# Hybrid decoder step: the output-gate tiles of the input projection move into the last attention step

## The chip, the cores and the metric

The kernel runs on one core of a Trainium2 chip. The metric is the device time of one execution in microseconds (us). TensorE does the matmuls, VectorE (DVE in the rows), ScalarE (ACT) and GpSimd (POOL) the elementwise work, and SyncE (SP) and ScalarE issue the transfers.

## What is computed

One layer of a decoder for a prompt of 1024 tokens and 8 decode rows. Cut to what matters:

```python
h = rms_norm(x, norm_mix)
fq, fk, fv, ff, gq, gk, gv, ga, gb, gz = split(h @ w_in)          # the input projection
fox = softmax_attention(fq, fk, fv, ff)                            # 8 heads, prompt causal, decode over pages
cq, ck, cv = silu(causal_conv4(gq, gk, gv))                        # per head of 128 channels, 4 heads
o = gated_delta_rule(l2norm(cq), l2norm(ck), cv, ga, gb)           # the recurrence
o = rms_norm(o) * silu(gz)                                         # gz is the output gate
x = x + concat(fox, o) @ w_out
x = x + (silu(conv3(h2 @ W_gate)) * (h2 @ W_up)) @ w_down          # h2 = rms_norm(x)
```

All of it is float32. A product of two matrices is made of three matmuls on rounded operands (high x high, high x low, low x high).

## The kernel before, in words

Four blocks follow each other, with a barrier of all engines between them: norm and gates, attention (`fox`), recurrence (`gdn`) and the dense part (`dense`). The change lies in the attention block, and in what it hands to the recurrence.

**Tiles and pieces.** The input projection has 28 tiles of 128 channels: v, k and q of four pairs of attention heads, and gq, gk, gv and gz of four recurrence heads. A tile has three pieces of 344 tokens; a piece is 24 matmuls (`Tiles.project`, L773) into one of two PSUM banks, which ScalarE empties. Pieces, the sums of squares and the turned convolution tail take the two banks in turn, in an order that `ring_counts` (L708) writes down ahead of time. The weights of a tile are loaded by ScalarE's queue into one raw buffer, rounded to the high half by ScalarE (`split`, L762) and made into the low half by GpSimd (`split_lo`, L769), two tiles ahead of their use.

**Steps and slots.** Attention runs in four steps, one for each pair of heads; a step has a prologue (slot -1) and eight slots, one for each block of 128 queries. Slot i issues on TensorE the scores of block i+1 (L1026), a projection piece, the values of block i-1 (L1055), the second part of the scores of i+1, then the turned probabilities of both heads (L1041), with further pieces between them. In step j the kernel also projects recurrence head j and, for the next step, attention pair j+1. VectorE takes in a slot the score rounds (L1417, L1426), the decode scores (L1446 to L1455), the copies of the turned probabilities (L1437), the sums of the value pages (L1473, L1475), and in slots 1, 2 and 4 the three further taps of a convolution (L1525). GpSimd weights the value pages (L1374) and makes the low halves. Each engine works through its own list in order and waits on semaphores.

**Where pieces stand.** A table gives the place of each piece in a step:

```python
PIECE_PLACE = ((-1, "a"), (-1, "b"), (0, "a"), (0, "b"), (1, "a"), (1, "b"), (2, "a"), (2, "b"), (3, "a"), (3, "b"),
               (4, "a"), (4, "b"), (5, "a"), (5, "b"), (5, "c"), (6, "a"), (6, "b"), (6, "c"), (7, "a"), (7, "b"), (7, "c"))
```

Steps 0 to 2 have seven tiles (gq, gk, gv, gz of head j, then v, k, q of pair j+1), 21 pieces in all places. Step 3 has four tiles: its last piece stands at 4b, and slots 5 to 7 of step 3 have none. GpSimd makes the low half of a tile in slots 0, 1, 3, 4, 5, 6 and 7 (`SPLIT_AT`). The gate tile goes into the second convolution buffer `ext[:, 1]`, gets its SiLU in slot 5 (L1327) and is stored to the scratch of the head (`store`, L1257).

**What the block hands on.** The recurrence works on heads in two pairs. The loads of the first pair (14 transfers of about 0.5 MB, `load_first_pair` of SP, L957 to L969) go into memory that the normalised input occupied, so they wait for the last piece of the projection, and, on SP's list, stand behind the value pages of the last decode row. SP then waits for the stores of mixed heads and decode rows, and the barrier follows. ScalarE ends with the key store of the last head, the store of the mixed heads (L1250), the exponentials of the decode rows and their store (L1254).

Of the kernel before, what the change touches and what calls it, by code (L numbers as in the profile page):

```python
# [30 lines left out]
TOK = SEQ + DEC  # L31
GRP = TOK // 3
# [641 lines left out]
NTILES = 28  # L674


def tile_of(kind, j):

    if kind in FOX_COL:
        return FOX_KINDS.index(kind) if j == 0 else 7 * j + FOX_KINDS.index(kind)  # L680
    return 3 + 7 * j + GDN_KINDS.index(kind)


def kind_of(n):
    if n < 3:
        return FOX_KINDS[n], 0
    j, i = divmod(n - 3, 7)
    return (GDN_KINDS[i], j) if i < 4 else (FOX_KINDS[i - 4], j + 1)


PIECE_PLACE = ((-1, "a"), (-1, "b"), (0, "a"), (0, "b"), (1, "a"), (1, "b"), (2, "a"), (2, "b"), (3, "a"), (3, "b"),
               (4, "a"), (4, "b"), (5, "a"), (5, "b"), (5, "c"), (6, "a"), (6, "b"), (6, "c"), (7, "a"), (7, "b"), (7, "c"))
# [6 lines left out]
def piece_places():  # L699

    pieces = {}
    for j in range(STEPS):
        for k, (slot, pos) in enumerate(PIECE_PLACE):
            n = 3 + 7 * j + k // NG
            if n < NTILES:
                pieces.setdefault((j, slot, pos), []).append((n, k % NG))
    return pieces
# [119 lines left out]
def fox(nc, t, v, tiles, front, first):  # L827

    with ExitStack() as scope:
# [23 lines left out]
        mix_out = conv[:, 2, 0:SEQ]  # L853
        kv_dec = sb("kv_dec", [DEC, 2, P])
# [64 lines left out]
        def _(sp):  # L919
# [2016 lines left out]
```

## Time and profile before

| | |
|---|---|
| median of 3 runs | 1741.84 us (1739.07 to 1745.44) |
| profiled execution, its own time | 1741.76 us |
| its span | 1740.2 us |
| TensorE busy | 1578.2 us, 91% |
| VectorE busy | 944.7 us, 54% |
| ScalarE busy | 663.8 us, 38% |
| GpSimd busy | 474.9 us, 27% |
| attention block, first transposes of step 0 to the first operation of the recurrence | 106.40 to 656.89 us |

The profile is one execution taken by the hardware profiler. A busy share is an average over stages with different limits; what a stage is bound by is read from the idle time ahead of its instructions and from who ended it. The granted clock of TensorE is given as a share of 2.4 GHz; it has two levels, 0.5 and 1. The turn of a step is seen in the trace by the eight transposes of v (L1073), at 106.40, 235.81, 371.85 and 510.75 us.

### The profile page before, as it was taken

The numbers are of one execution on the slowest core, as the hardware profiler recorded it, in microseconds if no ns is written. First come the engines' busy times: TensorE is split into PE (matmuls) and PEld (weight loads), VectorE is DVE, ScalarE is ACT, GpSimd is POOL, SyncE is SP. The second block draws the span as 40 slices with busy tenths as digits, with TensorE's granted clock in tenths as the row PEclk, the third lists the DMA queues.
The fourth block names the chain that finished last, engine by engine and source line by source line (L and its number), as shares of the span: only waits on it lengthen the run. The fifth ranks groups of instructions, "written<-read, shape, count | busy, mean of one in ns | idle before, by whom it ended". The sixth has DMA issues, their size and how long they took to land. (4 is left out here: it accounts for less than half of the span.)

```text
span 1740.2 us, 29659 instructions
## 1 busy us (share of the span) xinstructions
PE 1578.2 (91%) x10543; PEld 1486.1 (85%) x10543; DVE 944.7 (54%) x1696; ACT 663.8 (38%) x1051; POOL 474.9 (27%) x295
## 2 busy tenths in 40 slices
PE   6998898999899653788799999999999999999997
PEld 6987797787787533777699999999999999999997
DVE  4637749648747857554465444444444446344344
ACT  4424633733553542243443322222222223344444
POOL 3223234223223103040112122222222215344441
PEclk9899999998999866686899999999999999999999
DMA  5343443444344274213153211111111112211112
GB/s 160 90 122 107 126 147 110 123 136 126 90 150 122 73 239 156 99 54 124 30 195 98 62 48 40 44 48 48 48 48 37 48 48 79 85 43 55 44 61 98
DMA packets 223456, 159.39 MB, mean 92 GB/s; under 512 B 32417, under 2 KB 211521, under 8 KB 222416
## 3 DMA queue, kind: packets, MB, share of 16 engines
q1 hardware_dynamic: 177772, 121.26, 22.8%
q10 hardware_dynamic: 45064, 36.68, 6.7%
q8 instruction: 61, 1.00, 0.2%
q14 instruction: 47, 0.39, 0.1%
q0 software_dynamic: 512, 0.07, 0.1%
HBM read 123.68 MB, written 34.46 MB: 91 GB/s over the span
## 5 line engine op out<-in xcount | busy, mean ns | idle before, releaser
L217 PE MATMUL ps<-x_hi,w_hi 128*128 128x344 f32 x1584 | 508.3, 321 | 1.1 <-issue 1.1
L218 PE MATMUL ps<-x_lo,w_hi 128*128 128x344 f32 x1584 | 505.6, 319 | 0.0
L219 PE MATMUL ps<-x_hi,w_lo 128*128 128x344 f32 x1584 | 505.6, 319 | 0.0
L217 PEld LDWEIGHTS ps<-x_hi,w_hi 128*128 128x128 f32 x1584 | 297.7, 188 | 3.0 <-issue 1.4
L219 PEld LDWEIGHTS ps<-x_hi,w_lo 128*128 128x128 f32 x1584 | 298.0, 188 | 0.0
L218 PEld LDWEIGHTS ps<-x_lo,w_hi 128*128 128x128 f32 x1584 | 297.3, 188 | 0.1
L217 PE MATMUL ps<-h_hi,wm_hi 128*128 128x344 f32 x672 | 225.0, 335 | 2.6 <-ACT sqr L1193 1.4
L218 PE MATMUL ps<-h_lo,wm_hi 128*128 128x344 f32 x672 | 216.3, 322 | 0.0
L219 PE MATMUL ps<-h_hi,wm_lo 128*128 128x344 f32 x672 | 215.9, 321 | 0.0
L2526 POOL TENSOR_TENSOR w_lo<-w_raw,w_hi 128x1024 fp32r<-128x1024 f32 x42 | 109.9, 2618 | 371.4 <-ACT w_hi L2694 371.4
L2873 DVE TENSOR_TENSOR x_lo<-ffn_act,x_hi 128x2064 fp32r<-128x2064 f32 x36 | 87.1, 2421 | 122.5 <-ACT x_hi L2749 122.4
L217 PEld LDWEIGHTS ps<-h_hi,wm_hi 128*128 128x128 f32 x672 | 128.3, 191 | 27.3 <-issue 20.4
L2530 POOL TENSOR_TENSOR w_lo<-w_raw,w_hi 128x512 fp32r<-128x512 f32 x44 | 112.0, 2553 | 134.7 <-ACT w_hi L2736 134.7
L2694 ACT ACTIVATE w_hi<-w_raw 128x1024 fp32r<-128x1024 f32 x44 | 46.7, 1061 | 262.0 <-PE ps L219 262.0
L771 POOL TENSOR_TENSOR wm_lo<-wm_raw,wm_hi 128x1024 fp32r<-128x1024 f32 x28 | 70.9, 2533 | 260.0 <-ACT wm_hi L767 260.0
L2835 DVE TENSOR_TENSOR gate_ext<-ps,sums 128x344 f32<-128x344 f32 (+1 forms) x66 | 33.7, 514 | 190.3 <-PE ps L219 190.3
L218 PEld LDWEIGHTS ps<-h_lo,wm_hi 128*128 128x128 f32 x672 | 127.9, 190 | 0.5
L219 PEld LDWEIGHTS ps<-h_hi,wm_lo 128*128 128x128 f32 x672 | 127.8, 190 | 0.0
L2749 ACT ACTIVATE x_hi<-ffn_act 128x2064 fp32r<-128x2064 f32 x36 | 69.4, 1930 | 117.6 <-PE ps L219 117.6
L2846 DVE SCALAR_TENSOR_TENSOR sums<-gate_ext,fconv_f,sums 128x1048 f32<-128x1048 f32 x44 | 99.6, 2264 | 3.3
L1374 POOL TENSOR_TENSOR v_past<-v_past,fox_small 128x1024 f32<-128x1024 f32 x30 | 63.4, 2115 | 101.4 <-DMA v_past<-in_cache_v 101.4
L217 PE MATMUL ps<-mix_hi,w_hi 128*128 128x344 f32 x192 | 62.5, 326 | 10.0 <-DVE mix_lo L2803 10.0
(434 smaller groups left out, 2563.2 us busy)
## 6 DMA issues: line engine op xcount, KB each, us to landing
w_raw<-in_w_up SPq DMA_DIRECT2D x44, 512.0 KB, 3.8
k_past<-in_cache_k SPq DMA_DIRECT2D x256, 64.0 KB, 1.9
v_past<-in_cache_v SPq DMA_DIRECT2D x256, 64.0 KB, 2.0
wm_raw<-in_w_in ACTq DMA_DIRECT2D x28, 512.0 KB, 4.2
w_raw<-in_w_down SPq DMA_DIRECT2D x44, 256.0 KB, 2.8
gdn_scratch<-conv ACTq DMA_DIRECT2D x12, 528.0 KB, 4.6
xT<-x_scratch SPq DMA_DIRECT2D x1, 4128.0 KB, 13.0
x_scratch<-xT SPq DMA_DIRECT2D x8, 516.0 KB
```

The lines of the kernel that those rows point to most:

```text
L217: pe.matmul(out, w_hi, a_hi, start=first, stop=False)
L218: pe.matmul(out, w_hi, a_lo, start=False, stop=False)
L219: return pe.matmul(out, w_lo, a_hi, start=False, stop=last)
L771: pool.tensor_tensor(self.w_lo[:, n % 2], self.w_raw[:], self.w_hi[:, n % 2].bitcast(F32), ALU.subtract).then_inc(self.w_split_lo, 1)
L1374: pool.tensor_tensor(vb, vb, probs.unsqueeze(2).broadcast_to([P, 2 * PAGES, FD]), ALU.mult).then_inc(v_weighed.sem, 1)
L2526: pool.tensor_tensor(w_lo[:, i], w_raw[:, i], w_hi[:, i].bitcast(F32), ALU.subtract).then_inc(wu_lo, 1)
L2530: pool.tensor_tensor(unit_slot(w_lo, n), unit_slot(w_raw, n), unit_slot(w_hi, n).bitcast(F32), ALU.subtract).then_inc(wd_lo, 1)
L2694: act.activation(w_hi[:, i], w_raw[:, i], ACT.Copy).then_inc(wu_hi, 1)
L2749: act.activation(v.hi[:, slot:slot + 2], act_t[:, 2 * u:2 * u + 2], ACT.Copy).then_inc(rot_hi, 1)
L2835: ins = dve.tensor_tensor(gate[:, FTAPS - 1 + a:FTAPS - 1 + a + n], ps[:, g, 0:n], rstd[:, a:a + n], ALU.mult)
L2846: ins = dve.scalar_tensor_tensor(out=y, in0=gate[:, i:i + FCONV], scalar=par[:, i:i + 1], in1=y, op0=ALU.mult, op1=ALU.add)
L2873: dve.tensor_tensor(v.lo[:, slot:slot + 2], act_t[:, 2 * u:2 * u + 2], v.hi[:, slot:slot + 2].bitcast(F32), ALU.subtract).then_inc(rot_lo, 1)
```

## The change

The four gate tiles become the last four of the 28. Steps 0 to 2 have six tiles (gq, gk, gv, then v, k, q of the next pair), in 18 places: 3b, 5b and 5c are left out. Step 3 has gq, gk, gv and then gz of all four heads, in all 21 places. The gate of head 0 is evacuated into `vT`, of head 1 into `ext[:, 1]`, of head 2 into `ext[:, 0]`, of head 3 into `vT` again, once the store of head 0's gate is done. The gate of head 0 gets its SiLU and store in slot 5 of step 3, the other three behind the prologue that follows step 3. GpSimd makes the low half of tile n+2 in the slot where the third piece of tile n stands. The loads of the first pair are put in another order, and the two gate loads wait for the stores of all four gates.

```diff
-        return FOX_KINDS.index(kind) if j == 0 else 7 * j + FOX_KINDS.index(kind)
-    return 3 + 7 * j + GDN_KINDS.index(kind)
+        return 6 * j + FOX_KINDS.index(kind)
+    return FIRST_Z + j if kind == "gz" else 3 + 6 * j + GDN_KINDS.index(kind)
...
+GDN_PLACES = ((-1, "a"), (-1, "b"), (0, "a"), (0, "b"), (1, "a"), (1, "b"), (2, "a"), (2, "b"), (3, "a"))
+FOX_PLACES = ((4, "a"), (4, "b"), (5, "a"), (6, "a"), (6, "b"), (6, "c"), (7, "a"), (7, "b"), (7, "c"))
+Z_PLACES = ((3, "b"), (4, "a"), (4, "b"), (5, "a"), (5, "b"), (5, "c"), (6, "a"), (6, "b"), (6, "c"), (7, "a"), (7, "b"), (7, "c"))
...
+        z_rows = [vT[:], ext[:, 1, TAPS - 1:TAPS - 1 + TOK], ext[:, 0, TAPS - 1:TAPS - 1 + TOK], vT[:]]
...
-                for c in y_stored:
+                for c in y_stored[0:3]:
                     need(sp, c, PAIR, 0)
                 for h in range(PAIR):
...
                     sp.dma_start(first.qkv[h][:, 1], v.gdn_dram[h, 1]).then_inc(first.k_loaded[h], 16)
+                for h in range(PAIR):
                     sp.dma_start(first.qkv[h][:, 2], v.gdn_dram[h, 2]).then_inc(first.v_loaded[h], 16)
+                    sp.dma_start(first.qkv[h][:, 0], v.gdn_dram[h, 0]).then_inc(first.q_loaded[h], 16)
                 for h in range(PAIR):
-                    sp.dma_start(first.qkv[h][:, 0], v.gdn_dram[h, 0]).then_inc(first.q_loaded[h], 16)
                     sp.dma_start(blocks(first.s_dec[h]), t["state_gdn"][0, :, h:h + 1].rearrange("b a k e -> k (b a) e")).then_inc(first.s_loaded[h], 16)
+                need(sp, y_stored[3], STEPS, 0)
+                for h in range(PAIR):
                     sp.dma_start(first.z_silu[h], v.gdn_dram[h, 3][:, 0:TOK]).then_inc(first.z_loaded[h], 16)
...
-                    if y == 1:
-                        need(act, y_stored[3], j, 0)
-                    if y >= 2:
-                        need(act, conv_done, j, y - 1)
+                    if y == 2:
+                        need(act, conv_done, j, 1)
+                    if y == 3 and j in (1, 2):
+                        need(act, conv_done, STEPS - 1, j + 1)
...
+                    if y == 3 and j == 3:
+                        need(act, y_stored[3], 1, 0)
...
+            def silu_z(h):
+                act.activation(z_rows[h], z_rows[h], ACT.Silu).then_inc(z_done.sem, 1)
+
+            def store_z(h):
+                need(act, z_done, h, 1)
+                store(h, 3, z_rows[h])
...
                 prologue(j)
+                if j == STEPS:
+                    act.drain()
+                    for h in range(1, GH):
+                        silu_z(h)
+                    for h in range(1, GH):
+                        store_z(h)
...
-            SPLIT_AT = {0: 5, 1: 6, 3: 7, 4: 8, 5: 9, 6: 10, 7: 11}
...
-                    if j < STEPS and i in SPLIT_AT and SPLIT_AT[i] + 7 * j < NTILES:
-                        tiles.split_lo(pool, SPLIT_AT[i] + 7 * j)
+                    for pos in "abc":
+                        for tile, g in PIECES.get((j, i, pos), ()):
+                            if g == NG - 1 and tile + 2 < NTILES:
+                                tiles.split_lo(pool, tile + 2)
```

**ScalarE in slot 5 of step 2.** A row that reads `vT<-ps` empties one piece, `wm_hi` rounds a tile's weights, `probT` empties turned probabilities, `prob` is the exponential of scores, `conv_tail_rows` empties the convolution tail. Before:

```order
L800 ACTIVATE vT<-ps 128x344
L1228 ACTIVATE mix<-ps 128x128
L1222 ACTIVATE probT<-ps 128x512
L1216 ACTIVATE prob,fox_small<-prob,fox_small 128x896
L800 ACTIVATE vT<-ps 128x344
L760 DMA wm_raw<-in_w_in 128x8x128
L1222 ACTIVATE probT<-ps 128x512
L1216 ACTIVATE prob,fox_small<-prob,fox_small 128x896
L800 ACTIVATE vT<-ps 128x344
L767 ACTIVATE wm_hi<-wm_raw 128x1024
L1204 ACTIVATE conv_tail_rows<-ps 11x384
```

Now:

```order
L802 ACTIVATE vT<-ps 128x344
L769 ACTIVATE wm_hi<-wm_raw 128x1024
L1241 ACTIVATE mix<-ps 128x128
L1235 ACTIVATE probT<-ps 128x512
L1229 ACTIVATE prob,fox_small<-prob,fox_small 128x896
L1235 ACTIVATE probT<-ps 128x512
L1229 ACTIVATE prob,fox_small<-prob,fox_small 128x896
L1217 ACTIVATE conv_tail_rows<-ps 11x384
```

The two pieces at 5b and 5c are gone from between the turned probabilities and the tail; the piece at 5a has become the third of its tile, so the rounding of weights (and GpSimd's low half behind it) stands at the beginning of the slot, ahead of `mix` and the first `probT`. The activation of the gate later in the slot is gone too.

**ScalarE at the end of the block.** `mix<-ps` is the last block of values, `gdn_scratch<-conv` the key store of the last head, `mix_scratch` the stores of the mixed heads and of the decode rows, `fox_small` the exponentials. Before:

```order
L1228 ACTIVATE mix<-ps 128x128
L1257 DMA gdn_scratch<-conv 128x1056
L1250 DMA mix_scratch<-conv 128x1024
L1266 ACTIVATE fox_small<-fox_small 128x32
L1254 DMA mix_scratch<-fox_small 128x8
```

Now:

```order
L1241 ACTIVATE mix<-ps 128x128
L1270 DMA gdn_scratch<-conv 128x1056
L1273 ACT_TABLE_LOAD
L1273 ACTIVATE gdn_ext<-gdn_ext 128x1032 x2
L1273 ACTIVATE vT<-vT 128x1032
L1270 DMA gdn_scratch<-gdn_ext 128x1032 x2
L1270 DMA gdn_scratch<-vT 128x1032
L1263 DMA mix_scratch<-conv 128x1024
L1286 ACT_TABLE_LOAD
L1286 ACTIVATE fox_small<-fox_small 128x32
L1267 DMA mix_scratch<-fox_small 128x8
```

Three gate activations with their table load and three gate stores stand between the key store and the store of the mixed heads, and a further table load ahead of the exponentials.

**SP at the end of the block.** `gate_scratch` are the gate rows, `gdn_scratch` k, v, q (1056 wide) and the output gate (1032 wide), `in_state_gdn` the decode states. The last six rows before:

```order
L967 DMA g_ahead<-gdn_scratch 128x1056
L968 DMA g_ahead<-in_state_gdn 128x8x128
L969 DMA g_ahead<-gdn_scratch 128x1032
L967 DMA g_ahead<-gdn_scratch 128x1056
L968 DMA g_ahead<-in_state_gdn 128x8x128
L969 DMA g_ahead<-gdn_scratch 128x1032
```

All of the loads now:

```order
L966 DMA g_ahead<-gate_scratch 128x1024
L967 DMA g_ahead<-gate_scratch 128x1024
L968 DMA g_ahead<-gdn_scratch 128x1056
L966 DMA g_ahead<-gate_scratch 128x1024
L967 DMA g_ahead<-gate_scratch 128x1024
L968 DMA g_ahead<-gdn_scratch 128x1056
L970 DMA g_ahead<-gdn_scratch 128x1056
L971 DMA g_ahead<-gdn_scratch 128x1056
L970 DMA g_ahead<-gdn_scratch 128x1056
L971 DMA g_ahead<-gdn_scratch 128x1056
L973 DMA g_ahead<-in_state_gdn 128x8x128 x2
L976 DMA g_ahead<-gdn_scratch 128x1032 x2
```

The gate loads of both heads have moved behind all others; the wait for the stores of all four gates stands ahead of them.

## Rows read from the trace of the kernel before

**Rows 1.** The profile's page, part 1: busy time, share of the span and instructions per engine.

```profile
PE 1578.2 (91%) x10543; PEld 1486.1 (85%) x10543; DVE 944.7 (54%) x1696; ACT 663.8 (38%) x1051; POOL 474.9 (27%) x295
```

**Rows 2.** Windows: stretch and length, busy time (instructions) by engine, granted clock, DMA share, GB/s.

```profile
180.48:235.81 55.33, 50.82 (x357) 44.59 (x357) 31.45 (x62) 32.13 (x52) 16.22 (x7) 1.00 0.47 140
...
455.20:510.75 55.55, 50.78 (x356) 44.58 (x356) 31.34 (x62) 32.40 (x52) 16.09 (x7) 1.00 0.46 140
...
510.75:592.82 82.07, 75.16 (x491) 64.54 (x488) 60.93 (x133) 32.05 (x71) 26.47 (x18) 0.96 0.35 101
...
592.82:632.32 39.50, 21.64 (x148) 13.77 (x149) 30.59 (x61) 26.40 (x42) 4.53 (x3) 0.76 0.39 118
...
632.32:656.89 24.57, 10.96 (x51) 7.63 (x47) 9.07 (x25) 0.51 (x2) 0.50 (x1) 0.50 1.00 340
```

**Rows 3.** Windows, the same columns: one projection piece, 5b of step 2.

```profile
471.44:475.30 3.86, 3.86 (x28) 3.79 (x27) 2.14 (x4) 1.62 (x3) 0.00 (x0) 1.00 0.21 63
```

**Rows 4.** Timeline of TensorE, slot 5 of step 2: start, length, operation, [idle before <- whom].

```profile
460.82 1.31 PE L1055 MATMUL ps<-probT,v_nat 128*64 128x128 f32 x20
...
463.48 0.92 PE L1026 MATMUL ps<-kT,qT 64*128 64x384 f32 x4 [1.35 <-DVE fox_small L1417]
...
470.84 0.85 PE L1041 MATMUL ps<-ident,prob 128*128 128x128 f32 x6 [1.85 <-DVE probT L1437]
...
475.71 1.13 PE L1026 MATMUL ps<-kT,qT 64*128 64x512 f32 x4
```

**Rows 5.** Timeline of VectorE, slots 4 to 6 of step 2.

```profile
454.67 7.54 DVE L1525 SCALAR_TENSOR_TENSOR conv<-gdn_ext,fox_small,conv 128x1056 f32<-128x1056 f32 x3
...
477.06 0.69 DVE L1417 CUSTOM_DVE_ANT_0 prob<-ps,ck_row 128x512 f32<-128x512 f32 x1 [3.40 <-PE ps L1026]
```

**Rows 6.** Timeline of TensorE, slots 5 and 6 of step 3.

```profile
598.18 0.92 PE L1026 MATMUL ps<-kT,qT 64*128 64x384 f32 x4 [2.99 <-DVE fox_small L1417]
...
605.88 1.51 PE L1041 MATMUL ps<-ident,prob 128*128 128x128 f32 x6 [5.81 <-DVE probT L1437]
...
607.96 2.05 PE L1026 MATMUL ps<-kT,qT 64*128 64x512 f32 x4
```

**Rows 7.** Timeline of VectorE, slots 0 and 1 of step 2.

```profile
395.31 1.75 DVE L1450 SCALAR_TENSOR_TENSOR fox_small<-fox_small 128x16 f32<-128x16 f32 x1
...
406.14 0.18 DVE L1450 SCALAR_TENSOR_TENSOR fox_small<-fox_small 128x16 f32<-128x16 f32 x1
```

**Rows 8.** Windows: a stretch of slots 5 and 6 of step 3.

```profile
599.60:609.90 10.30, 4.49 (x16) 2.13 (x14) 8.19 (x19) 3.60 (x7) 1.90 (x1) 0.50 0.17 44
```

**Rows 9.** Timeline of GpSimd, slot 4 of step 2.

```profile
455.06 3.15 POOL L771 TENSOR_TENSOR wm_lo<-wm_raw,wm_hi 128x1024 fp32r<-128x1024 f32 x1 [13.23 <-ACT wm_hi L767]
```

**Rows 10.** Timeline of VectorE, slot 4 of step 3.

```profile
592.80 4.11 DVE L1525 SCALAR_TENSOR_TENSOR conv<-gdn_ext,fox_small,conv 128x1056 f32<-128x1056 f32 x3
```

**Rows 11.** Timeline of VectorE, slot 3 of step 0.

```profile
173.12 0.35 DVE L1417 CUSTOM_DVE_ANT_0 prob<-ps,ck_row,fox_small 128x128 f32<-128x128 f32 x1 [4.28 <-PE ps L1026]
```

**Rows 12.** Timeline of ScalarE, end of step 3 and of the block.

```profile
613.02 1.05 ACT L1327 ACTIVATE gdn_ext<-gdn_ext 128x1032 f32<-128x1032 f32 x1
...
641.94 0.33 ACTq L1250 DMA_DIRECT2D mix_scratch<-conv  x1
```

**Rows 13.** Timeline of SP, the loads of the first pair.

```profile
632.32 0.33 SPq L962 DMA_DIRECT2D g_ahead<-gate_scratch  x1
...
649.94 2.53 SPq L969 DMA_DIRECT2D g_ahead<-gdn_scratch  x1
```

**Rows 14.** DMA issues from 611 to 649 us: count, KB each, median us to landing.

```profile
gdn_scratch<-gdn_ext ACTq DMA_DIRECT2D x1, 516.0 KB, 4.1
...
mix_scratch<-conv ACTq DMA_DIRECT2D x1, 512.0 KB, 8.3
...
mix_scratch<-fox_small ACTq DMA_DIRECT2D x1, 4.0 KB, 6.4
```

**Rows 15.** Timeline of VectorE, the first operation of the recurrence block.

```profile
656.89 0.18 DVE L2158 COPY g_small<-dec_gates 128x16 f32<-128x16 f32 x1 [8.09 <-PEq L153]
```

More of the change, by code:

```diff
@@ L674 @@
 NTILES = 28
+FIRST_Z = NTILES - GH
 def tile_of(kind, j):
     if kind in FOX_COL:
-        return FOX_KINDS.index(kind) if j == 0 else 7 * j + FOX_KINDS.index(kind)
-    return 3 + 7 * j + GDN_KINDS.index(kind)
+        return 6 * j + FOX_KINDS.index(kind)
+    return FIRST_Z + j if kind == "gz" else 3 + 6 * j + GDN_KINDS.index(kind)
 def kind_of(n):
@@ L686, in kind_of @@
         return FOX_KINDS[n], 0
[L687 to L692, printed above, removed]
+    if n >= FIRST_Z:
+        return "gz", n - FIRST_Z
+    j, i = divmod(n - 3, 6)
+    return (GDN_KINDS[i], j) if i < 3 else (FOX_KINDS[i - 3], j + 1)
+GDN_PLACES = ((-1, "a"), (-1, "b"), (0, "a"), (0, "b"), (1, "a"), (1, "b"), (2, "a"), (2, "b"), (3, "a"))
+FOX_PLACES = ((4, "a"), (4, "b"), (5, "a"), (6, "a"), (6, "b"), (6, "c"), (7, "a"), (7, "b"), (7, "c"))
+Z_PLACES = ((3, "b"), (4, "a"), (4, "b"), (5, "a"), (5, "b"), (5, "c"), (6, "a"), (6, "b"), (6, "c"), (7, "a"), (7, "b"), (7, "c"))
 EARLY_PIECES = 9
@@ L702, in piece_places @@
     for j in range(STEPS):
[L703 to L706, printed above, removed]
+        for k, (slot, pos) in enumerate(GDN_PLACES + (FOX_PLACES if j < STEPS - 1 else Z_PLACES)):
+            pieces.setdefault((j, slot, pos), []).append((3 + 6 * j + k // NG, k % NG))
     return pieces
@@ L900, in fox @@
         y_stored = [count(f"gdn_stored{y}", 16) for y in range(4)]
+        z_done = count("z_silu", 1)
         ext_zeroed = v.mixer_sem("m_ext_zeroed")
@@ L1159, in evacuate_gdn @@
                         need(act, conv_done, j, 0)
-                    if y == 1:
-                        need(act, y_stored[3], j, 0)
-                    if y >= 2:
-                        need(act, conv_done, j, y - 1)
+                    if y == 2:
+                        need(act, conv_done, j, 1)
+                    if y == 3 and j in (1, 2):
+                        need(act, conv_done, STEPS - 1, j + 1)
+                    if y == 3 and j == 0:
+                        need(act, nat_turned, STEPS - 1, 1)
+                        need(act, dec_cols, STEPS - 1, 1)
+                        need(act, self_done, STEPS - 1, 1)
+                    if y == 3 and j == 3:
+                        need(act, y_stored[3], 1, 0)
                 src, a, e = ps[:, ring_bank(r), 0:GRP], g * GRP, ext[:, y % 2]
                 if y == 3:
-                    act.activation(e[:, TAPS - 1 + a:TAPS - 1 + a + GRP], src, ACT.Copy).then_inc(piece_out, 1)
+                    act.activation(z_rows[j][:, a:a + GRP], src, ACT.Copy).then_inc(piece_out, 1)
                 else:
@@ L1325, in slot @@
                     act.activation(conv[:, 2], conv[:, 2], ACT.Silu).then_inc(conv_silu.sem, 1)
-                    z = ext[:, 1, TAPS - 1:TAPS - 1 + TOK]
-                    act.activation(z, z, ACT.Silu).then_inc(conv_silu.sem, 1)
+                    if j == STEPS - 1:
+                        silu_z(0)
                     square(j, 1)
-                    need(act, conv_silu, j, 2)
+                    need(act, conv_silu, j, 1)
                     store(j, 2, conv[:, 2])
-                    store(j, 3, z)
+                    if j == STEPS - 1:
+                        store_z(0)
                 if i == 6:
```

2 lines of the change are left out of this document (1 added, 1 removed).

## The prediction

> **What bounds the kernel now.** I read the page first: TensorE is busy for 91% of the span, so time can only be won where it waits [rows 1]. I then cut the attention block into stretches with the view of busy time by windows [rows 2]. The first two rows are the same stretch of steps 0 and 2 (step 1 reads like step 0), from the scores of slot 6, which open slot 5, to the end of the step. They last 55.33 and 55.55 us at a granted clock of 1.00, and TensorE is busy for 50.8 of them. Step 3 has no projection piece there: after 82.07 us of its own it reaches the first load of the next block in 39.50 us, with TensorE busy for 21.64 and the clock at 0.76. The last row is the way from that load to the first instruction of the next block, 24.57 us in which the DMA share is 1.00. The change fills step 3's stretch with work of the others, so the question is what a piece is worth where it leaves.
>
> A piece is 24 matmuls in 3.86 us at the full clock [rows 3]. Nine leave (positions 3b, 5b and 5c of steps 0 to 2): 9 x 3.86 = 34.7 us of TensorE. That is the gain if TensorE were the only bound at these places.
>
> It isn't. In slot 5 of step 2 TensorE waits 1.35 us for VectorE before the second scores of slot 6, and 1.85 us before it turns the second head's probabilities [rows 4]. VectorE works from 454.67 with one gap over 1 us; it waits longer only at 477.06, 3.40 us, for the scores of slot 7, which stand behind pieces 5b and 5c [rows 5]. So in slot 5 VectorE's queue and TensorE's take turns. Step 3 shows VectorE's own pace, since it has no piece there: from scores to scores 592.82 to 607.96, 15.14 us, in place of 455.20 to 475.71, 20.51 us, with three pieces [rows 2, 4, 6].
>
> **The change, part by part.** Times are against the profiled execution, 1741.76 us, of which the span is 1740.2; the median of the runs, 1741.84, is the same to 0.1.
>
> *Step 3 becomes full.* Its slots -1 to 4 keep their twelve pieces. Slots 5 to 7 get nine, at the places that steps 0 to 2 used, so I take their length, 55.4. The last piece then ends at 592.82 + 55.4 = 648.2, if nothing before is shorter. The first pair's loads overwrite the normalised input, so they wait for that piece. Before, they started at 632.32, when the last value pages had been issued. Cost: 648.2 - 632.3 = **+15.9 us**. The pages are not late: VectorE's sums that free them lie some 6 us ahead of a step's end.
>
> *Slot 5 of steps 0 to 2 loses 5b and 5c.* I start from the 15.14 us. Piece 5a stays: 1.13 (scores) + 3.86 + 1.31 (values) = 6.3 us [rows 3, 4], against 598.18 - 592.82 = 5.4 at which step 3's second scores came after waiting 2.99 us for VectorE [rows 6], so +0.9. GpSimd's low-half split comes with each third piece: it leaves slot 4 and now lands beside the decode scores of slot 5. What that costs is bounded from both sides: nothing, or what the same neighbours cost in slot 1 of that step, where a small VectorE operation took 1.75 us in place of 0.18 [rows 7], once for each of GpSimd's two operations: 3.1. I take 1.2, since most of the split falls on score operations that read PSUM, and only the weighting behind it meets the decode products. So 17.2 us. Then the clock: where step 3 idles 5.81 us here, it is granted 0.50 from 599.6 to 609.9, and the scores of slot 7 take 2.05 us in place of 1.13 [rows 4, 6, 8]. Steps 0 to 2 would idle about as long (from the second scores of slot 6 to VectorE's copy), so +0.9 for the scores and some 0.4 on piece 6a. Saving: 20.5 - 17.2 - 1.3 = **2.0 us a step**; bounds 0.1 (full contention) and 5.4 (no contention, and the clock full throughout, which also takes some 1.0 off the 15.14, for the turn of 1.51 us and the tail behind it). Behind slot 5 nothing is lost again: slots 6 and 7 keep six pieces and TensorE.
>
> *The split leaves slot 4.* Beside it [rows 9] the three convolution taps take 7.54 us, without it 4.11 [rows 5, 10]. This gain is inside the 15.14 already, and so is not counted twice. In step 3 the split of a gate tile comes into slot 4, as in the 55.4.
>
> The Trainium skill, GPSIMD Engine Reference, section 8 Key points, says that GpSimd shares its SBUF interfaces with VectorE and contends with instructions that have two SBUF inputs. The trace agrees in the 7.54. If by that rule a moved split always cost its 3.4 us again, of the 2.0 us a step nothing would be left and the sum would be 1755.
>
> *Slot 3 loses 3b.* In steps 1 and 2 VectorE reaches the next scores later than TensorE would give them anyway, by the same alternation: 0.5 and 0.2. In step 0, without decode results of a step before, VectorE waits 4.28 us for the second scores of slot 5 [rows 11]; ScalarE's squares and evacuations follow close behind, so I take 2.5 of it, between 0 and 4.3.
>
> Sum of the savings: 3 x 2.0 + 2.5 + 0.5 + 0.2 = **-9.2 us**. Ends: 3 x 0.1 = 0 and 3 x 5.4 + 4.3 + 0.7 = 21.
>
> *ScalarE* loses three gate activations of 1.05 us [rows 12] and three stores of 516 KB in steps 0 to 2; both hide beside TensorE there, nothing is gained.
>
> *The end of the block.* A table load, three activations of 1.05 us and three stores come behind the last head's key store on ScalarE, ahead of the store of the mixed heads and of the exponentials of the decode rows. These wait for VectorE's normalising and logs, which took until 641.94 before (the store of the mixed heads [rows 12]), 9.6 us behind the start of the loads, so the activations are covered. SP issues twelve loads, waits for the gate stores, issues two. Before, the issue of the loads took from 632.32 to 652.47 [rows 13], the store of the decode rows (4 KB) took 6.4 us to land [rows 14], and VectorE began the next block at 656.89 [rows 15]. Behind the change the decode result comes as long after the last piece (its work is the same, without a backlog on VectorE and at the full clock at first), and its store stands behind 2 MB on ScalarE's queue. A 512 KB store took 8.3 us beside the loads, one of 516 KB took 4.1 without them [rows 14]. I estimate 25 us from the last piece to the next block, in place of 24.57: **+0.5 us**; bounds -1.5 (two loads fewer in the way) and +6 (gate stores served last).
>
> Sum: +15.9 - 9.2 + 0.5 = +7.2, so **1749.0 us**. The recurrence and the feed-forward are untouched.
>
> **Rivals.**
> 1. *The pieces are worth nearly all they weigh*, and the time is not longer. VectorE's taps shrink to 4.1, the split meets operations that read PSUM only, and TensorE doesn't fall to half clock. Then the savings are at their upper end: 1741.8 + 15.9 - 21 + 0.5 = 1737. It decides from 16.4 us of savings (15.9 + 0.5). For it: the 4.28 us in step 0, the 3.40 in step 2 [rows 5, 11]. Against: the 2.99 and 5.81 us that step 3 waits for VectorE without any piece [rows 6].
> 2. *The stretch before the next block grows by its bytes.* Three gate stores are 1.55 MB more in a stretch whose DMA share is 1.00 at 340 GB/s [rows 2]: 4.6 us more, 1753, up to 1757 if SP's wait for them holds the last two loads. For it: 8.3 against 4.1 [rows 14]. Against: the two gate loads, 1.03 MB, now come last, and nothing in the block waits for their landing. The Trainium skill, DMA: Bandwidth & Descriptors, section Issuing engines are not separate DMA queues, states the same mechanism: DMAs from all engines run on the same 16 and interleave, so ScalarE's queue is no way round SP's; by that rule alone the sum is this 1753.
> 3. *The savings are nothing*: contention and clock eat them, as at the lower bound: 1741.8 + 15.9 + 0.5 = 1758.
>
> **How the numbers follow.** 0.3% is 5.2 us, about what a measurement can tell from no change. Forecast 0.50, of which 0.28 above 1747.0 and 0.22 below; rival 1 0.24, half of it below 1736.6; rival 2 0.18, slower; rival 3 0.08, slower. Faster 0.12, same 0.34, slower 0.54. The range from 1736 to 1757 takes in the forecast with savings from 1 to 22 us, so rival 1, and rival 2's 1753. The forecast's own range is 1744 to 1754.
>
> **What would show it.** In the changed profile: the last stretch of steps 0 to 2 (slot 5 to the end) near 53 us in place of 55.4, with TensorE waiting 6 to 7 us for VectorE ahead of the second turn in slot 5 and a clock of 0.5 behind it; taps of slot 4 near 4.1; step 3 at 55 us there; first loads near 639; next block 24 to 26 us later. The prediction is wrong if slot 5 falls by over 5 us a step (rival 1), or if the way from the last piece to the next block is over 28 us (rival 2).

## The result, and the profile after

The changed kernel takes 1750.18 us (median of 14 runs), the kernel before 1743.61 us (median of 14 in the same comparison). The ratio is 1.0035, with a 95% interval from 1.0025 to 1.0046: the change makes the kernel about 6 us slower. One run of the kernel before (6.4 ms) and two of the changed one (3.0 and 4.1 ms) fell into a slow state; the ratio leaves them out, the medians do not. The profiled execution of the change took 1747.67 us, with a span of 1746.1; that of before had 1740.2.

The page's first part, after [rows 1]:

```profile
PE 1581.6 (91%) x10543; PEld 1490.1 (85%) x10543; DVE 939.1 (54%) x1696; ACT 667.1 (38%) x1053; POOL 472.2 (27%) x295
```

The same stretches as in [rows 2], by windows of the changed kernel (length, busy time and instructions of PE, PEld, DVE, ACT, POOL, then granted clock, DMA share, GB/s). The first three rows are slot 5 to the end of steps 0, 1 and 2, the next two are step 3 (up to slot 5, and from there to the first load), the last is the way from that load to the next block.

```profile
177.73:229.10 51.37, 44.65 (x309) 38.10 (x309) 29.38 (x62) 29.77 (x48) 11.10 (x6) 0.93 0.49 144
312.13:364.72 52.59, 45.39 (x308) 38.67 (x308) 29.61 (x64) 29.88 (x48) 8.51 (x4) 0.94 0.45 132
448.66:501.56 52.90, 45.12 (x309) 38.38 (x309) 29.90 (x62) 29.89 (x48) 10.57 (x6) 0.94 0.45 134
...
501.56:584.37 82.81, 78.26 (x492) 67.41 (x489) 59.70 (x133) 33.49 (x73) 28.06 (x18) 0.92 0.40 113
584.37:640.38 56.01, 52.44 (x358) 46.16 (x359) 32.86 (x61) 30.86 (x50) 12.84 (x7) 0.97 0.32 96
640.38:667.09 26.71, 8.23 (x55) 6.29 (x55) 8.56 (x24) 6.60 (x9) 0.00 (x0) 0.59 0.99 350
```

Step 3's last stretch went from 39.50 to 56.01 us. The last stretches of steps 0 to 2 lost only 2.7 to 4.0 us each for two pieces of 3.86 us, and their clock fell from 1.00 to 0.93 or 0.94.

TensorE in slot 5 of step 2, by the timeline, which answers to [rows 4] (start, length, operation, idle before it and who ended it):

```profile
454.93 0.92 PE L1033 MATMUL ps<-kT,qT 64*128 64x384 f32 x4
...
463.18 1.51 PE L1048 MATMUL ps<-ident,prob 128*128 128x128 f32 x6 [6.53 <-DVE probT L1465]
...
465.27 2.08 PE L1033 MATMUL ps<-kT,qT 64*128 64x512 f32 x4
```

TensorE now waits 6.53 us for VectorE ahead of the second turn, where it waited 1.85. Behind the wait the turn takes 1.51 us in place of 0.85 and the scores of slot 7 2.08 in place of 1.13. By windows, the clock is half there:

```profile
461.10:468.00 6.90, 4.82 (x16) 2.78 (x17) 5.10 (x10) 1.98 (x4) 1.08 (x1) 0.51 0.10 28
```

VectorE in slots 4 and 5 of that step, which answers to [rows 5, 7]:

```profile
447.79 5.45 DVE L1553 SCALAR_TENSOR_TENSOR conv<-gdn_ext,fox_small,conv 128x1056 f32<-128x1056 f32 x3
...
461.14 1.07 DVE L1478 SCALAR_TENSOR_TENSOR fox_small<-fox_small 128x16 f32<-128x16 f32 x1
```

The taps take 5.45 us (4.11 in steps 0 and 1) in place of 7.54. The low half that left them costs 0.9 us in slot 5: 1.07 in place of 0.17 on one decode operation.

Slot 4 of step 1, where 3b is gone, on TensorE:

```profile
298.76 1.09 PE L1062 MATMUL ps<-probT,v_nat 128*64 128x128 f32 x16 [2.90 <-issue]
302.26 1.22 PE L1033 MATMUL ps<-kT,qT 64*128 64x256 f32 x4 [2.40 <-DVE fox_small L1445]
```

It waits 5.3 us in two goes. The first of these, put down to "issue", ends when VectorE has copied the turned probabilities (from 297.98, 0.68 us). Behind them the clock is half again:

```profile
300.70:307.50 6.80, 5.24 (x18) 4.08 (x19) 4.70 (x15) 3.35 (x8) 0.00 (x0) 0.50 0.40 111
```

At the end of the block, SP (first line: start of the loads; the others: the loads of the states and of the gates) and the landing of ScalarE's last stores (count, KB each, us to landing):

```profile
640.38 0.33 SPq L966 DMA_DIRECT2D g_ahead<-gate_scratch  x1
...
645.85 15.79 SPq L973 DMA_DIRECT2D g_ahead<-in_state_gdn  x2
661.69 3.67 SPq L976 DMA_DIRECT2D g_ahead<-gdn_scratch  x2
```

```profile
gdn_scratch<-vT ACTq DMA_DIRECT2D x1, 516.0 KB, 12.8
...
mix_scratch<-fox_small ACTq DMA_DIRECT2D x1, 4.0 KB, 7.3
```

The issue of the loads ends at 665.36. The last gate store was issued at 647.15 and so lands at 659.95, 1.7 us before the gate loads are issued, so they don't wait for it. The store of the decode rows was issued at 656.56 and so lands at 663.9. Before, the issue ended at 652.47 and the decode rows landed at about 655.2 [rows 13, 14]. The next block began 1.7 us behind that landing before, and begins 1.7 us behind the end of SP's issue now (667.09). So the barrier waited for the small store before, and waits for SP's own issue now. In a second profile of the kernel before the two came together, the store at 654.8 and the issue at 654.7, and the block began at 656.50.

### The profile page after: what moved, and what is told of

Read it like the earlier page. It is cut to its first block and busy times, and to the rows that moved or that the text cites. A ratio compares the mean times of both kernels' runs of the same rounds, so it can differ in the third digit from the quotient of the medians.

```text
span 1746.1 us, 29660 instructions
## 1 busy us (share of the span) xinstructions
PE 1581.6 (91%) x10543; PEld 1490.1 (85%) x10543; DVE 939.1 (54%) x1696; ACT 667.1 (38%) x1053; POOL 472.2 (27%) x295
## 5 line engine op out<-in xcount | busy, mean ns | idle before, releaser
L217 PE MATMUL ps<-h_hi,wm_hi 128*128 128x344 f32 x672 | 229.3, 341 | 1.2 <-ACT vT L802 1.0
```

The costliest lines, as they stand in the source:

```text
L217: pe.matmul(out, w_hi, a_hi, start=first, stop=False)
```

## The whole sum, stretch by stretch

Differences to the first profile of before, in us. "Before again" and "after again" are second profiles of the same two programs (experiments 1 and 2), which show how far one execution differs from another.

| stretch | forecast | after | after again | before again |
|---|---|---|---|---|
| up to the first turn of step 0 | 0 | -0.5 | +0.2 | -0.4 |
| steps 0 to 2, slots -1 to 4 | -3.2 | +0.6 | -1.8 | -1.4 |
| steps 0 to 2, slots 5 to 7 | -6.0 | -9.3 | -9.7 | +1.1 |
| step 3, slots -1 to 4 | 0 | +0.7 | -0.6 | -0.1 |
| step 3, slot 5 to the first load | +15.9 | +16.5 | +16.5 | +3.1 |
| first load to the next block | +0.5 | +2.1 | +2.2 | -2.7 |
| from there to the end | 0 | -4.3 | -1.6 | -0.1 |
| span | +7.2 | +5.9 | +5.2 | -0.5 |

In "before again" the loads began 3.1 us later from slot 5, and the block still ended only 0.4 us later: it was not the start of the loads that set the end before. The measure that doesn't depend on it is slot 5 of step 3 to the next block: 64.1 and 64.5 us before, 82.7 and 82.8 after. The stretch of step 3 in "before again":

```profile
592.01:634.58 42.57, 25.05 (x158) 16.77 (x159) 31.87 (x64) 26.40 (x42) 6.30 (x5) 0.74 0.35 110
```

Its slot 5 took 16.67 us, where the first profile had 15.14.

## Experiments

**1 and 2. The two kernels once more.** No edit.

> The kernel before, profiled a second time. The question is the stretch from the first VectorE operation of the recurrence to the end: 1083.3 us in the first profile of before, 1079.0 in the first of the change, with the same instructions. If the 4.3 us come from where the half clock of TensorE happens to fall in an execution, a second profile of the same kernel differs from its first by some us there (1079 to 1084). If they belong to the change, this one reads 1083 again, within 0.7.

> The changed kernel, profiled a second time. By the chance of the half clock the stretch from the first VectorE operation of the recurrence to the end lies anywhere from 1078 to 1084 us; if its 4.3 us belong to the change, it reads 1079 again, within 0.7. The time is 1750, ratio to before 1.0035, either way.

Before again: 1741.37 us (one run). After again: 1749.09 us, ratio 1.0038 (1.0024 to 1.0052). The stretch from the next block's first operation to the end was 1083.2 in before again, as in its first profile, and 1081.7 in after again, against 1079.0. So it moves by 2.7 us between two executions of one program, but not in the two of before. The kernel before thus read as if the 4.3 us belonged to the change, the changed kernel did not. Experiment 4 decides against the first reading: keep_3b_late has the new order of the loads and the three late gate stores, and read 1083.1. Three windows of 13.7 us, 116.8 us behind the first operation of that block, in the first profile of before, in keep_3b_late and in the first of after:

```profile
773.69:787.39 13.70, 11.93 (x17) 5.42 (x18) 9.25 (x13) 1.15 (x1) 4.44 (x3) 0.50 0.39 101
```

```profile
794.17:807.87 13.70, 12.04 (x17) 5.54 (x18) 9.25 (x13) 1.01 (x1) 4.33 (x3) 0.51 0.39 100
```

```profile
783.89:797.59 13.70, 10.47 (x20) 4.66 (x19) 8.97 (x16) 4.28 (x8) 3.80 (x2) 0.75 0.33 91
```

Where the half clock falls in the same places, keep_3b_late takes as long as before; where it covers half of this window, the kernel is 4.3 us sooner. So the gain of 1.6 to 4.3 us is no work saved; it goes with the half clock, which in these executions fell elsewhere. What decides where it falls wasn't settled, nor whether the change has a part in it: all three profiles with the old order of the loads (before, before again and experiment 5) took 1083.2 or 1083.3 us, and ten of the eleven with the new order 1077.5 to 1082.0.

**3. The place 3b kept, 5a empty** (keep_3b), and **4. the same with the low half later on GpSimd's list** (keep_3b_late).

```diff
-FOX_PLACES = ((4, "a"), (4, "b"), (5, "a"), (6, "a"), (6, "b"), (6, "c"), (7, "a"), (7, "b"), (7, "c"))
+FOX_PLACES = ((3, "b"), (4, "a"), (4, "b"), (6, "a"), (6, "b"), (6, "c"), (7, "a"), (7, "b"), (7, "c"))
```

> The place 3b comes back in steps 0 to 2 and 5a goes in its place, so slot 5 has no piece there. Theory: leaving 3b out gave 2.3 us in step 0 only and lost 2.3 and 0.6 in steps 1 and 2, since TensorE then waits for VectorE and is given half the clock; slots -1 to 4 go back to 74.1, 80.7 and 83.4 us, slot 5 falls from 15.6, 16.0, 16.6 to about 15.1 each. Sum +2.3 - 2.3 - 0.6 - 2.9 = -3.5 against the change: 1746.5. Rival: the half clock only moves on, into a longer wait in slot 5 (9 us) and into slot 6, and the sum is within 1 of the change: 1750.

keep_3b: 1761.18 us, ratio 1.0097 (1.0071 to 1.0123). The theory missed by 15 us. Slot 5 of steps 0 to 2 took 19.9, 19.5 and 19.6 us without a single piece. VectorE and GpSimd at the end of slot 4 of step 2, and what TensorE waits:

```profile
457.38 8.07 DVE L1553 SCALAR_TENSOR_TENSOR conv<-gdn_ext,fox_small,conv 128x1056 f32<-128x1056 f32 x3
```

```profile
457.40 2.36 POOL L773 TENSOR_TENSOR wm_lo<-wm_raw,wm_hi 128x1024 fp32r<-128x1024 f32 x1 [13.42 <-ACT wm_hi L769]
459.72 2.92 POOL L1401 TENSOR_TENSOR v_past<-v_past,fox_small 128x1024 f32<-128x1024 f32 x1
462.60 1.74 POOL L1393 TENSOR_TENSOR front<-ck_row,causal 128x256 f32<-128x256 f32 x1
```

```profile
466.73 1.65 PE L1033 MATMUL ps<-kT,qT 64*128 64x384 f32 x4 [6.56 <-DVE fox_small L1445]
...
475.30 1.51 PE L1048 MATMUL ps<-ident,prob 128*128 128x128 f32 x6 [5.45 <-DVE probT L1465]
```

With the third piece of v back at 4b the low half that comes with it fell beside the taps again, and they took 8.07 us. TensorE, with no piece to fill the time, waited 12 us in two goes, at a granted clock of 0.62 over slot 5. In the change the piece 5a is what keeps the low half off the taps: ScalarE rounds the weights only behind it.

> As keep_3b (3b has its piece again, slot 5 has none), but the low half that fell beside the taps of slot 4 is issued in slot 5. Theory: keep_3b was 12 us above the change because the taps took 8 us there; now they take 4.1 to 5.5, slot 5 falls from 19.6 to about 16.3, slots 6 and 7 stay near 36 by the half clock, slots -1 to 4 read 74.1, 81, 83; step 0 loses 2.3 and steps 1 and 2 gain up to 2 against the change: 1748 to 1752. Rival: slot 5 without a piece is long for another reason and stays at 19.5: 1760.

```diff
+                    late = [(j, 4, "b")] if i == 5 and j < STEPS - 1 else []
+                    for place in late + [(j, i, pos) for pos in "abc"]:
+                        for tile, g in PIECES.get(place, ()):
+                            if g == NG - 1 and tile + 2 < NTILES and (i != 4 or j == STEPS - 1):
```

1760.72 us, ratio 1.0113 (1.0077 to 1.0150), with slot 5 at 19.2, 18.0 and 20.2 us: the rival's number, but not for its reason. The edit didn't do what it was meant to. GpSimd came to slot 5's list at once and worked through all three operations beside the same taps, which took 7.77 us in step 2:

```profile
455.21 1.95 POOL L1401 TENSOR_TENSOR v_past<-v_past,fox_small 128x1024 f32<-128x1024 f32 x1 [13.09 <-DMA v_past<-in_cache_v]
457.12 1.74 POOL L1393 TENSOR_TENSOR front<-ck_row,causal 128x256 f32<-128x256 f32 x1
458.82 3.35 POOL L773 TENSOR_TENSOR wm_lo<-wm_raw,wm_hi 128x1024 fp32r<-128x1024 f32 x1
```

With 3b kept, step 1 up to slot 4 took 82.1 (keep_3b) and 82.4 us (keep_3b_late), 0.2 to 1.0 less than the 83.0 and 82.6 of the change. So leaving 3b out gains nothing there, but its absence isn't shown to be what made step 1 longer than before's 80.7 either: with the piece back, most of the difference stays.

**5. The low half alone** (before_split5): the kernel before, all pieces in their places, with the low half of slot 4 one slot later.

```diff
+                    if j < STEPS - 1 and i == 5:
+                        tiles.split_lo(pool, SPLIT_AT[4] + 7 * j)
-                    if j < STEPS and i in SPLIT_AT and SPLIT_AT[i] + 7 * j < NTILES:
+                    if j < STEPS and i in SPLIT_AT and SPLIT_AT[i] + 7 * j < NTILES and (i != 4 or j == STEPS - 1):
```

> The kernel before, all 21 pieces in their places; only GpSimd's low half of slot 4 (steps 0 to 2) is issued one slot later, as the change does. Theory: in slot 5 VectorE is late because the three taps run beside that low half (7.5 us in place of 4.1 to 5.5); without it TensorE's waits of 1.6 and 1.5 us in slot 5 go, slot 5 falls from 20.3 to 18 us a step, and the time from 1742.7 to about 1736: then two of the 4.3 us that the change gave in slot 5 are the low half's and not the two pieces'. Rival: beside the decode scores of slot 5 it costs as much, slot 5 stays at 20.3 and the time at 1742 to 1743.

1742.38 us, ratio 1.0005 (0.9990 to 1.0019). Slot 5 fell as the theory said, from 20.3 to 18.6, 18.8 and 19.6 us (taps 5.9, 4.1, 4.1), so about 1.3 us a step of what the change won in slot 5 belong to the low half and not to the pieces. But the time did not follow, so the forecast of 1736 missed. In step 1, slots -1 to 4 took 86.06 us at a clock of 0.90, against 80.71 at 0.96 before; why wasn't followed up, and there is one profile of it:

```profile
181.07:199.71 18.64, 16.72 (x116) 14.42 (x115) 14.29 (x26) 11.04 (x20) 7.42 (x3) 1.00 0.32 90
...
234.77:320.83 86.06, 79.49 (x492) 68.41 (x489) 63.43 (x130) 33.88 (x73) 31.42 (x20) 0.90 0.37 108
```

**6. Matmuls of no use in slot 5** (warm5), and **7. in slot 4 too** (warm45). They go into the PSUM bank that the convolution tail uses next, and their result is never read.

```diff
+            def keep_busy(r, n):
+                pe.wait_ge(piece_out, r - 1)
+                for _ in range(n):
+                    pe.matmul(ps[:, ring_bank(r), 0:GRP], v.hi[:, 0, 0:P], v.hi[:, 0, 0:GRP], start=True, stop=True)
...
                 project(j, i, "b")
+                if j < STEPS - 1 and i == TAIL_SLOT:
+                    keep_busy(RING_AT["tail", j], 32)
```

> The change, with 32 matmuls of no use (5.1 us) ahead of the second head's turn in slot 5 of steps 0 to 2, where TensorE waited 5.5, 5.9 and 6.5 us for VectorE. Theory: what slots 6 and 7 lost (35.8, 36.6, 36.3 in place of 35.05 us) is the half clock granted behind that wait; it goes, the second turn takes 0.85 in place of 1.5 us and the scores of slot 7 1.1 in place of 2.1, so some 2.5 us a step come back: 1743 to 1745. Rival: slots 6 and 7 are longer because VectorE or ScalarE come later to them; then they stay at 35.8 to 36.6 and the time at 1749 to 1751, more if the matmuls run over.

1741.15 us, ratio 0.9992 (0.9978 to 1.0006), beside 1749.09 for the change in the same comparison: 8 us less, a little more than forecast. The last stretches of steps 0 to 2, and TensorE in slot 5 of step 2:

```profile
179.35:229.01 49.66, 47.96 (x341) 42.24 (x341) 29.24 (x62) 29.72 (x48) 11.41 (x6) 1.00 0.49 145
311.21:362.60 51.39, 48.03 (x341) 42.23 (x340) 31.14 (x65) 29.79 (x48) 9.55 (x6) 1.00 0.47 139
445.37:495.36 49.99, 47.94 (x341) 42.21 (x340) 28.56 (x63) 29.90 (x48) 8.55 (x4) 1.00 0.45 134
```

```profile
453.12 5.29 PE L1078 MATMUL ps<-h_hi 128*128 128x344 f32 x32
459.23 0.84 PE L1048 MATMUL ps<-ident,prob 128*128 128x128 f32 x6 [0.83 <-DVE probT L1472]
```

The clock stays at 1.00, the turn takes 0.84 us, and slots 6 and 7 are back at 35.04, 35.03 and 35.02. Step 1 is the longest of the three, since VectorE came 1.8 us behind the useless matmuls there. The three stretches are together 5.5 us shorter than in the second profile of the change. The other stretches make 1.5 us more: 4.2 less behind the block (1077.5, at a granted clock of 0.79 in its first 230 us), and 2.7 more elsewhere. So the half clock behind the longer wait took back about 1.8 us a step. This is shown by taking it away, with the wait for VectorE left as it is.

> As warm5, with 14 and 8 further matmuls of no use in slot 4 of steps 1 and 2, where TensorE waits 3.2 and 1.2 to 1.5 us for VectorE since 3b is gone. Theory: the half clock that stands behind these waits (6.8 us in each step) goes too and slots -1 to 4 of steps 1 and 2 fall from 82.2 and 82.8 us to 80.7 to 81.5: 2 to 3 us less than warm5, 1738 to 1739. Rival: VectorE is the bound there, the half clock costs nothing in slot 4 and the time stays at 1741.

1737.64 us, ratio 0.9957 (0.9941 to 0.9972). Slots -1 to 4 of steps 1 and 2 fell from 82.2 and 82.8 to 81.2 and 80.9 at a clock of 0.96 in place of 0.92, as the theory said. Its rows:

```profile
228.31:309.50 81.19, 75.13 (x489) 64.21 (x486) 60.51 (x129) 32.46 (x71) 28.89 (x19) 0.96 0.39 113
360.99:441.89 80.90, 75.03 (x490) 63.72 (x487) 60.30 (x130) 32.47 (x71) 28.85 (x18) 0.96 0.39 112
```

Whether the whole kernel gained these 2.9 us the profile doesn't show: in it the last stretch of step 2 took 53.50 us where warm5 has 49.99, and its span is 1739.0 beside 1738.5. By the times warm45 is the faster one, 0.9957 (5 runs) against 0.9992 (10 runs), in two comparisons.

**8. The gate of head 1 stored early** (z1_early).

```diff
                     if j == STEPS - 1:
                         silu_z(0)
+                        silu_z(1)
...
                         store_z(0)
+                        store_z(1)
...
-                    for h in range(1, GH):
+                    for h in range(2, GH):
```

> The change, with the gate of head 1 given its SiLU and stored in slot 5 of step 3 beside head 0's, so that one activation and one store of 516 KB less stand at the end of the block. Theory: the way from the last piece to the next block grew from 24.6 to 26.7 us by bytes that move at some 410 GB/s there; 0.53 MB less make it 25.4, with SyncE's last load issued 1.3 us sooner. Rival: the three stores are covered and the way is longer by ScalarE's list (table loads, activations ahead of the store of the mixed heads) or by the order of the loads: then it stays at 26.7. The time of the whole moves by no more than 1.3 either way.

1749.91 us, ratio 1.0028 (1.0013 to 1.0042), no different from the change; the last piece to the next block took 25.65 us:

```profile
642.33:667.98 25.65, 8.05 (x55) 6.29 (x55) 8.57 (x23) 5.65 (x8) 0.00 (x0) 0.63 1.00 346
```

With 0.53 MB less this way is 1.1 us shorter than in the two profiles of the change (26.71 and 26.79), near the 1.3 of the theory. It doesn't prove the theory. From slot 5 of step 3 to the next block it took 82.8 us as in the change, because the loads began 1.1 us later, and the same way read 25.2 us in warm45 with all three late stores. What holds in all seven profiles of the new order that were read for it (the change twice, warm45, z1_early, spread, spread_c and spread_busy) is that the next block begins 1.7 us behind the end of SP's issue, beside a DMA share of 0.97 to 1.00 in the rows of the change and of z1_early. So SP's issue ends the block; that it is held up by the bytes is likely, but the new order of the loads, which came with them, wasn't tested alone.

**9 and 10. Other places left empty** (spread, spread_late), and **11. with the last piece behind the last turn** (spread_c, with the early store of experiment 8). The pieces of q go ahead of k's.

```diff
-FOX_PLACES = ((4, "a"), (4, "b"), (5, "a"), (6, "a"), (6, "b"), (6, "c"), (7, "a"), (7, "b"), (7, "c"))
+FOX_PLACES = ((3, "b"), (4, "a"), (4, "b"), (5, "a"), (5, "b"), (6, "b"), (6, "c"), (7, "a"), (7, "b"))
```

> The same three gate tiles leave steps 0 to 2, but the empty places are 5c, 6a and 7c in place of 3b, 5b and 5c (the pieces of q come ahead of k's for that). Theory: a piece is worth its 3.86 us only where TensorE doesn't wait for VectorE, as in slots 6 and 7 (35.05 us with six pieces, of which TensorE is busy for all but 1 to 2 us; 24.4 us in step 3 with none): these fall to 27.5 to 28.5; slot 5 (two pieces, the low half beside the taps) to 19; slots -1 to 4 stay at 74.1, 80.7, 83.4. So -8.5 a step against before, +16.4 in step 3, +2 at the end: about 1735. Rival: VectorE bounds slots 6 and 7 too once two pieces go, and the half clock takes what is left: 1743 or more.

> As spread, with the low half of slot 4 issued in slot 5. Theory: taps 4.1 to 5.5 us in place of 7.5, slot 5 at 17 in place of 19, so 5 to 6 us less than spread: about 1729. Rival: the same as spread within 1.5, if slot 5 is bound by its two pieces and the decode scores.

spread: 1736.51 us, ratio 0.9976 (0.9958 to 0.9994). spread_late: 1738.30 us, ratio 0.9983 (0.9960 to 1.0006), no different from spread, so its theory of 5 to 6 us less missed. The low half still met the taps in step 0 (7.93 us) and in step 1 (6.05); only in step 2 did they take 4.11. Slot 5 took 17.1, 17.2 and 16.6 us there, and 16.7, 17.1 and 17.6 in spread. Slots 6 and 7 of spread:

```profile
199.39:227.67 28.28, 26.24 (x194) 22.84 (x194) 17.11 (x34) 19.51 (x31) 5.10 (x2) 1.00 0.53 164
328.45:356.59 28.14, 26.23 (x194) 22.84 (x194) 17.02 (x34) 19.52 (x31) 5.34 (x2) 1.00 0.53 158
```

Two pieces less made 28.1 to 29.0 of 35.05 us, where 27.3 would be their whole weight. A part is given back at once: from the first turn of v to the first scores the next steps took 9.5, 11.9 and 9.2 us in place of 7.8, since TensorE came sooner to a copy of ScalarE's and waited for it (1.66 us in step 1, 2.45 in step 2).

> As spread (empty places 5c, 6a, 7b instead of 5c, 6a, 7c: the last piece of a step stands behind the second turn of slot 7), and the gate of head 1 stored early. Theory: in spread TensorE waited 1.4 to 2.5 us a step for the copy of the last probabilities, in front of the values that follow; the piece now fills that wait, unless it comes late to the turn of k: 1.5 us less a step, 1.3 less at the end, so some 5 us less than spread, 1731. Rival: the wait only moves ahead of the second turn of slot 7 (VectorE's copy), and it reads as spread, 1736.

1734.58 us, ratio 0.9938 (0.9926 to 0.9951): 0.6% faster than before. The next step starts at 7.8 us again, with slots 6 and 7 at 29.3, 30.0 and 29.2:

```profile
199.03:228.37 29.34, 26.43 (x194) 22.82 (x194) 19.26 (x39) 19.66 (x31) 5.10 (x2) 1.00 0.55 168
326.24:356.23 29.99, 28.15 (x193) 23.83 (x193) 20.19 (x39) 19.77 (x31) 4.31 (x2) 0.94 0.55 160
```

With experiment 12 it is the best version of this study. The same gate tiles move into step 3 as in the change. What differs is the places that they leave empty, the order of q and k, which wasn't tested alone, and the early store, which alone changed nothing (experiment 8).

**12. Fillers there as well** (spread_busy): keep_busy with 30, 8, 8 and 10 matmuls in the four waits that its expectation names.

> spread_c with matmuls of no use where its TensorE still waits: 30 in slot 3 of step 0 (a wait of 5.8 us), 8 ahead of the past values in slot 2 (1.3 to 2.7), 8 in slot 4 of steps 1 and 2 (2.1), 10 ahead of the second turn in slot 5 (1.7 to 2.3). Theory: the half clock behind these waits costs here too; spread_c was granted it for 50 us before the first loads, of which some 35 lie in steps 0 to 3 outside the end; with half of that gone and a third of it on the path, 4 to 6 us less: 1729 to 1731. Rival: where two pieces stand in a slot the waits are too short to bring the half clock on the path, and the fillers come late themselves: 1735 or more.

1734.26 us, ratio 0.9945 (0.9927 to 0.9962), no different from spread_c. Slot 5 grew from 16.7, 17.3 and 17.0 to 17.9, 18.4 and 19.0 us. The fillers outlasted VectorE's copy ahead of the second turn in step 1 alone, by 0.8 us. In steps 0 and 2 that copy itself came 1.2 and 2.0 us later behind the slot's start than in spread_c, and why wasn't settled.

## Why the prediction was right, and where its steps were not

The prediction was right in sign and size: 1749.0 forecast, 1750.18 measured, inside the range and in the case that had half the chance. It was partly luck, since terms cancel: slots -1 to 4 of steps 0 to 2 came out 3.8 us dearer than forecast and the recurrence 4.3 us cheaper, where the second profile has 1.4 and 1.6.

- **Step 3 becomes full: right.** 56.01 us were measured for 55.4, so +16.5 for +15.9. The loads began at the last piece, as was said.
- **Slot 5: right in the mechanism, mis-sized in the number.** The second scores came 6.27 us behind the first (6.3 forecast), TensorE waited 5.5, 5.9 and 6.5 us for VectorE (6 to 7), the taps took 4.1 to 5.5 (4.1), and the clock fell to 0.5 behind it. Slot 5 itself took 15.55, 16.02 and 16.61 us for the 17.2 of the forecast, and slots 6 and 7 gave back 0.8, 1.5 and 1.3 for the 1.3 put at the clock. So the clock's term held, and the low half's "1.2" was too dear: on the decode operations that it met it cost 0.2 in steps 0 and 1 (1.41 and 1.42 in place of 1.22) and 0.9 in step 2. The three steps saved 9.3 us where three times 2.0 was forecast. The base of that sum, 15.14 us, was itself not firm: the second profile of before has 16.67 for it. "Behind slot 5 nothing is lost again" holds only beyond that 1.3, which was lost in slots 6 and 7.
- **3b: right in step 0, wrong in steps 1 and 2.** 2.3 us for 2.5 in step 0: 4.0 less in slot 3 and 1.7 more in slot 4. By TensorE's list it is slot 4 in which the wait of [rows 11] lies. In steps 1 and 2 the forecast was +0.5 and +0.2 of savings; measured were losses of 2.3 and 0.6, and in the second profile a loss of 1.9 and a gain of 1.4. TensorE waits for VectorE in slot 4 there, at a half clock behind the wait (0.92 for the stretch of step 1, 0.96 before), and experiment 7 got 1.0 and 1.9 us back by filling the wait. No gain shows beyond the 1 to 2 us by which two profiles differ there. How much of the loss is 3b's is open, since experiments 3 and 4 put the piece back and step 1 still took 82.1 and 82.4 us.
- **The low half.** The Trainium skill, GPSIMD Engine Reference, § 8 Key points (contention with VectorE's instructions of two SBUF inputs), had been weighed: by it alone the saving in slot 5 would have been nothing. The trace agrees that such operations suffer (the taps: 4.1 us alone, 8.07 beside three GpSimd operations), but the moved low half met other operations and slot 5 fell by 3.9 to 4.7 us: the measurement decides against 1755.
- **The end of the block: too cheap.** 26.7 us were measured for 25, inside the bounds, though above the 24 to 26 that were named as its sign. The likely reason is that of rival 2, at less than half its price: +2.1 where the bytes alone gave 4.6. The Trainium skill, DMA: Bandwidth & Descriptors, section Issuing engines are not separate DMA queues, says that transfers of all engines share the same 16; experiment 8 fits it with 1.1 us for 0.53 MB, but doesn't prove it. In the first profile of before the end had hung on the landing of a 4 KB store and not on the bytes, which leaves less than the 4.6 to be added.
- **"The recurrence and the feed-forward are untouched": true of their work, not of their time.** They were 4.3 and 1.6 us shorter in the two profiles, in step with where the half clock fell.
- **Rival 1 fell** (slot 5 never lost over 5 us a step), and so did rival 3.

Together: -3.3 (slots 5 to 7) +3.8 (slots -1 to 4) +0.7 (step 3 up to slot 5) +0.6 (slot 5 of step 3 on) +1.6 (end) -4.3 (recurrence) -0.5 (start) make, with rounding, the -1.3 by which the profile's +5.9 lies below the forecast of +7.2.

## What to carry to other kernels

Before work is moved out of a place, ask which engine ends the wait there: a piece was worth 2.5 to 2.9 us of its 3.86 where TensorE was the bound (slots 6 and 7, spread_c), some 1.6 where TensorE and VectorE took turns (slot 5, with what the low half gave), and nothing that can be told from the scatter where TensorE waited for VectorE anyway (3b in steps 1 and 2). Moving the same tiles from other places, with q ahead of k, turned +0.35% into -0.6%. A forecast of a few us needs a second profile of the same program: one stretch of this kernel moves by 2 to 3 us between executions.

## What the runs showed of the hardware that was not expected

- Useless matmuls made the kernel faster: 32 of them in each of three waits of 5.5 to 6.6 us took it from 1749.09 to 1741.15 us. 5.5 us of that lie in the three stretches where the half clock (1.2 GHz) that TensorE had been granted behind those waits went, and the mean granted clock rose from 0.93 and 0.94 to 1.00.
- The same stretch behind the block, with the same work, took 1077.5 to 1083.3 us over the 14 profiles here. Its length went roughly with the granted clock over its first 230 us: 0.75 in the four that took 1083.1 to 1083.3, 0.76 to 0.77 in the nine of 1079.0 to 1082.0, 0.79 at 1077.5. Within the nine the two are not in step.

```profile
656.50:886.50 230.00, 168.85 (x1454) 154.14 (x1455) 126.19 (x251) 78.85 (x184) 38.82 (x45) 0.75 0.32 107
```

```profile
667.09:897.09 230.00, 169.11 (x1481) 154.90 (x1482) 127.68 (x255) 81.25 (x188) 39.10 (x46) 0.77 0.32 106
```

```profile
661.00:891.00 230.00, 167.68 (x1484) 153.09 (x1485) 127.11 (x256) 81.53 (x189) 40.09 (x46) 0.79 0.32 107
```

These are windows of before again, of the change and of warm5.

- The taps slow down by whatever GpSimd does beside them, not by the low half alone: 7.77 us beside the weighting, the mask row and the low half together, in an order that put the low half last, and 5.45 us beside the weighting and the mask row without the low half (step 2 of the change).
